# Work moved between stages and engines of a diffusion layer: two feature tiles, value groups and low parts

**Profiler page.** How to read it: one execution, slowest core, us unless ns; L and a number is a source line. 1 busy time by engine, 2 the same in 40 slices (tenths; PEclk the granted TensorE clock), 3 DMA queues, 4 the chain that set the end, 5 groups by cost and what they waited for, 6 DMA issues and landing times. The chain is left out here.

```text
span 3690.1 us, 47623 instructions
## 1 busy us (share of the span) xinstructions
PE 3142.2 (85%) x15281; PEld 2073.2 (56%) x15281; DVE 2621.4 (71%) x5938; ACT 1070.7 (29%) x1912; POOL 1960.5 (53%) x1770
## 2 busy tenths in 40 slices
PE   6875999698979896576588999989999899999994
PEld 4654446465433333455466666666667666666663
DVE  2328787796657778988687777767777677776446
ACT  4621244464110011577122222222222122222112
POOL 0002655354338884543554667666766666665442
PEclk9987999898989998889799999999999999999997
DMA  9342876677759983599987999999999999999996
GB/s 332 136 144 75 274 260 227 197 230 250 285 193 339 328 311 126 206 377 329 375 305 280 383 393 394 403 364 378 394 399 387 360 384 380 387 374 368 367 348 240
DMA packets 408633, 1133.04 MB, mean 307 GB/s; under 512 B 34040, under 2 KB 125432, under 8 KB 408368
## 3 DMA queue, kind: packets, MB, share of 16 engines
q0 software_dynamic: 221184, 805.40, 58.7%
q1 hardware_dynamic: 170880, 314.44, 23.8%
q10 hardware_dynamic: 16432, 11.50, 1.0%
HBM read 1077.51 MB, written 53.71 MB: 307 GB/s over the span
## 5 line engine op out<-in xcount | busy, mean ns | idle before, releaser
L2443 POOL DMA_INDIRECT exp_value_row<-in_v_rows,exp_v_id x512 | 615.0, 1201 | 260.8 <-issue 153.9
L2435 POOL DMA_INDIRECT edge_row<-in_u_rows,edge_u_id x424 | 469.0, 1106 | 353.7 <-DVE edge_dot L2494 158.8
L2494 DVE CUSTOM_DVE_ANT_0 edge_row<-edge_row,edge_x 128x1024 f32<-128x1024 f32 x424 | 517.2, 1220 | 178.7 <-DMA edge_row<-in_u_rows,edge_u_id 137.6
L384 POOL DMA_INDIRECT ahead_row<-in_u_rows,keep_expert_id x256 | 326.5, 1275 | 339.8 <-DVE keep_dot L394 277.6
L2340 PE MATMUL exp_o_ps<-exp_v_hi,exp_w_hi 128*128 128x512 f32 x1024 | 343.9, 419 | 128.9 <-DVE keep_acc L2555 122.1
L2325 PE MATMUL exp_a_ps<-exp_xT_hi,exp_u_hi 128*128 128x512 f32 x1024 | 410.7, 401 | 19.1 <-DVE exp_u_lo L2463 9.8
L2555 DVE TENSOR_TENSOR keep_acc<-exp_o_ps,keep_acc 128x1024 f32<-128x1024 f32 x256 | 311.5, 1220 | 156.5 <-PE exp_o_ps L2340 119.2
L2325 PE MATMUL exp_a_ps<-exp_xT_lo,exp_u_hi 128*128 128x512 f32 x1024 | 403.1, 394 | 0.3 <-issue 0.3
L2325 PE MATMUL exp_a_ps<-exp_xT_hi,exp_u_lo 128*128 128x512 f32 x1024 | 402.0, 393 | 0.4 <-issue 0.2
L394 DVE CUSTOM_DVE_ANT_0 ahead_row<-ahead_row,ahead_x 128x1024 f32<-128x1024 f32 x256 | 304.9, 1221 | 86.5 <-DMA ahead_row<-in_u_rows,keep_expert_id 83.1
L2340 PE MATMUL exp_o_ps<-exp_v_lo,exp_w_hi 128*128 128x512 f32 x1024 | 331.2, 406 | 0.0
(11 more groups left out here) (402 smaller groups left out, 5355.0 us busy)
## 6 DMA issues: line engine op xcount, KB each, us to landing
exp_v_raw<-in_v_rows SPq DMA_DIRECT2D x128, 512.0 KB
edge_u_raw<-in_uT SPq DMA_DIRECT2D x128, 512.0 KB
exp_g_raw<-scratch_g SPq DMA_DIRECT2D x128, 256.0 KB
scratch_g<-place_grid SPq DMA_DIRECT2D x3, 8192.0 KB, 57.2
proj_ctx_mod_slab<-in_w_mod SPq DMA_DIRECT2D x8, 2048.0 KB, 15.5
heads_early_room<-in_w_in SPq DMA_DIRECT2D x10, 1024.0 KB, 10.7
mod_slab<-in_w_mod SPq DMA_DIRECT2D x4, 2048.0 KB, 19.4
queries_slab<-in_w_q SPq DMA_DIRECT2D x4, 2048.0 KB, 37.5
```

What stands on the lines that cost most here:

```text
L384: nc.gpsimd.indirect_dma_start(out=ahead.row[:, n % KEY_RING, :], out_offset=None, in_=io["u_rows"], in_offset=bass.IndirectOffsetOnAxis(a ...
L2435: nc.gpsimd.indirect_dma_start(out=row, out_offset=None, in_=io["u_rows"], in_offset=bass.IndirectOffsetOnAxis(ap=u_id[:, parity, j:j + 1] ...
L2443: nc.gpsimd.indirect_dma_start(out=value_row[:, 4 * (j % 2) + t, :], out_offset=None, in_=io["v_rows"].rearrange("a b n -> (a b) n"), in_o ...
L2494: nc.vector.tensor_tensor_reduce(out=row, in0=row, in1=x, scale=1.0, scalar=0.0, op0=ALU.mult, op1=ALU.add, accum_out=dot[:, parity, j:j + ...
```

**Starting point.**

| | before |
|---|---|
| median time | 3698.86 us |
| profiled execution | 3691.97 us, span 3690.1 us |
| PE, DVE busy | 3142.2 us (85%), 2621.4 us (71%) |
| ACT, POOL busy | 1070.7 us (29%), 1960.5 us (53%) |
| DMA | 1133.04 MB, mean 307 GB/s |
| granted TensorE clock, mean | 0.937 of full speed |

**Computes.**

```python
def mixing_inputs(x, mod, norm_w, w_in):
    h = modulate(rmsnorm(x, norm_w), mod[:, 0], mod[:, 1])
    q, k, v, xr, yr = split(h @ w_in)            # 5 x 512 columns
# attention (heads A), and RG-LRU (heads B) over xr, yr:
def bidir_rglru(xr, yr, h0, conv_w, conv_b, ...):
    xc = centred_depthwise_conv(xr, conv_w, conv_b)   # 4 taps
    # gates r, i = sigmoid(xc @ blocks); a = exp(8 r log_sigmoid(lam))
    # scans forward and backward; y = (h_f + h_b) * gelu(yr)
def peer_ffn(x, w_q, sub_keys, u, v):
    q = x @ w_q                                  # 8 heads, 2 halves
    s = q @ sub_keys                             # 128 keys a half
    # top 16 a half, best 16 sums: 128 of 16,384 experts a token, weights g
    act = gelu(einsum('cd,ced->ce', x_c, u[e_c]))
    return einsum('ce,ced->cd', g * act, v[e_c])
```

**Modification.** Three things move. First, while the context's routing runs, TensorE makes feature tiles 0 and 1 of the latent projection's first slab; ScalarE writes them to `front`, which lies in the room of `v`, and the convolution reads them there. Second, the value groups of the latent routing are given to its eight parts by a table (8, 8, 8, 8, 6, 4, 4 and the rest behind the last scores; before, 8 to a part until the fifty were used), and GpSimd gathers fewer of them with each pair of units in the second half. Third, in mode "keys" the low part of `v` is computed by GpSimd, ahead of its fifth and its ninth key gather, and no longer by VectorE.

```diff
+FRONT_TILES = 2
 # projection_and_rg_lru
+            if front is not None:
+                pe.sem_inc(made, FRONT_TILES)
             for a in range(SLABS):
                 for slot in range(SLOTS_PER_SLAB):
                     if a:
                         gate_products(a - 1, slot)
-                    features(a, slot)
+                    if front is None or a or slot >= 2 * FRONT_TILES:
+                        features(a, slot)
...
-            act.sem_inc(taken, 2)
+            act.sem_inc(taken, 2 if front is None else 2 + FRONT_TILES)
...
-            for slot in range(SLOTS_PER_SLAB):
+            for slot in range(0 if front is None else 2 * FRONT_TILES, SLOTS_PER_SLAB):
                 copy_features(0, slot)
...
+                x = fused[:, X0 + ct, :] if front is None or ct >= FRONT_TILES else front[:, ct, :]
 # routing
+    VALUES_IN_PART = {(0, 1): 8, (1, 0): 8, (1, 1): 8, (2, 0): 8, (2, 1): 6, (3, 0): 4, (3, 1): 4}
...
+                        taken = VALUES_IN_PART.get((a, c), 0) // 4 + (ct < VALUES_IN_PART.get((a, c), 0) % 4)
...
-                            if k == KD // 2 - 1 and (a or c):
-                                values(1)
+                            if k == KD // 2 - 1:
+                                values(taken // 2)
...
-                        if a or c:
-                            values(1)
+                        values(taken - taken // 2)
...
+            pe.wait_ge(q_ready, 4 * C * SLABS)
+            if front is not None:
+                pe.wait_ge(*early.loaded(0, 0))
+                for ct in range(FRONT_TILES):
+                    for k in range(KD):
+                        for c, (at, width) in enumerate(LAT.chunks):
+                            last = nc.tensor.matmul(q_ps[2 * ct + c][:, 0:width], early.slab(0, 0)[:, k, ct * P:(ct + 1) * P],
+                                                    h2T[:, k, at:at + width], start=(k == 0), stop=(k == KD - 1))
+                    last.then_inc(front_made, 1)
+                pe.wait_ge(front_taken, FRONT_TILES)
             pe.wait_ge(ids_ready, 1)
-            pe.wait_ge(q_ready, 4 * C * SLABS)
...
+            if front is not None:
+                for ct in range(FRONT_TILES):
+                    act.wait_ge(front_made, ct + 1)
+                    for c, (at, width) in enumerate(LAT.chunks):
+                        last = nc.scalar.activation(front[:, ct, at:at + width], q_ps[2 * ct + c][:, 0:width], ACT.Copy)
+                    last.then_inc(front_taken, 1)
...
-                values(2)
+                values(2 if unit < UNITS // 2 else 0)
 # experts, GpSimd
-                for what, j, n, t in moves:
+                low_at = {4: 0, 8: 1} if mode == "keys" else {}
+                for step, (what, j, n, t) in enumerate(moves):
+                    if step in low_at:
+                        e = low_at[step]
+                        pool.wait_ge(v_hi_ready, 2 * r + e + 1)
+                        pool.sem_inc(passed, 1)
+                        nc.gpsimd.tensor_tensor(v[parity][1][:, e, :], v_raw[:, e, :], f32(v[parity][0][:, e, :]),
+                                                ALU.subtract).then_inc(v_ready, 1)
 # experts, VectorE
                 def split_v(e):
-                    if not last:
+                    if not last and mode != "keys":
                         split(v[parity][1][:, e, :], v_raw[:, e, :], v[parity][0][:, e, :], v_hi_ready, v_ready, 2 * r + e)
```

More of the change, by code:

```diff
@@ L536, in load_half, with projection_and_rg_lru @@
       .then_inc(early.slab_in[a % early.count][n], 16)
-def projection_and_rg_lru(nc, io, keep, g, hT, fused, v, early, ahead=None, units=(), spare=None):
+def projection_and_rg_lru(nc, io, keep, g, hT, fused, v, early, ahead=None, units=(), spare=None, front=None):
     w_mod = io["w_mod"].rearrange("(j p) n -> p j n", p=P)
@@ L853, in convolve @@
                 tap_col = lambda n: cols[:, n, ct:ct + 1]
-                c.link(nc.vector.tensor_scalar(fused[:, ct, :], fused[:, X0 + ct, :], tap_col(2), tap_col(4),
+                x = fused[:, X0 + ct, :] if front is None or ct >= FRONT_TILES else front[:, ct, :]
+                c.link(nc.vector.tensor_scalar(fused[:, ct, :], x, tap_col(2), tap_col(4),
                                                ALU.mult, ALU.add))
@@ L858, in convolve @@
                     c.link(nc.vector.scalar_tensor_tensor(
-                        fused[:, ct, lo:hi], fused[:, X0 + ct, lo + shift:hi + shift], tap_col(tap),
+                        fused[:, ct, lo:hi], x[:, lo + shift:hi + shift], tap_col(tap),
                         fused[:, ct, lo:hi], ALU.mult, ALU.add))
@@ L1420, in load, with routing @@
         sp.dma_start(self.keysT[:, :, :], io["keysT"]).then_inc(self.keys_in, 16)
-def routing(nc, io, keep, g, h2T, scratch, routes, ahead=None, val=None, early=None, queries=None):
+def routing(nc, io, keep, g, h2T, scratch, routes, ahead=None, val=None, early=None, queries=None, front=None):
     first, second, weight = routes
@@ L1486, in routing @@
         ids_turned = s.sem("ids_turned")
+        front_made = s.sem("front_made")
+        front_taken = s.sem("front_taken")
         own = s.sem("own_vector")
@@ L2580, in body, with finish @@
                     add_tile(1, DENSE_TILES - 1)
-            walk(dve, body)
+            def finish(k):
+                if isinstance(k, int) and k < 0:
+                    dve.wait_ge(v_ready, 2 * FIRST)
+            walk(dve, body, finish)
 EARLY_TILES = 3
@@ L2736, in program @@
                     early.hold(e)
-                    routing(nc, io, keep, CTX, featT, scratch, routes, ahead=ahead, early=early)
+                    v = e.sb("v", [P, LAT.tiles, SLAB])
+                    front = v[:, 0:2 * FRONT_TILES, :].rearrange("p (c i) n -> p c (i n)", i=2)
+                    routing(nc, io, keep, CTX, featT, scratch, routes, ahead=ahead, early=early, front=front)
                     with Scope(nc, "heads") as h:
                         fused = h.sb("fused", [P, K0 + 4, LAT.tokens])
-                        v = h.sb("v", [P, LAT.tiles, SLAB])
                         units = range(CONTEXT_GATHER * SLOTS)
                         projection_and_rg_lru(nc, io, keep, LAT, featT, fused, v, early, ahead, units[:PROJECTION_DOTS],
-                                              spare=[keep["acc"][:, n, :] for n in range(3)])
+                                              spare=[keep["acc"][:, n, :] for n in range(3)], front=front)
                         attention(nc, io, keep, LAT, fused, v, featT, early, ahead,
```

**After the run.** Run time went up by 1.8%.

The changed kernel takes 3768.85 us, the median of 9 runs (3748.9 to 3774.24), beside 3699.69 us (3676.65 to 3710.68, 10 runs, the three of the first table among them) for the kernel before on the same chip. The ratio is 1.0179, with a 95% interval of 1.0152 to 1.0206: slower, well clear of the noise, though the interval leaves open whether by a full 2%.

A forecast was written before the change was run, and what follows sets the result against it. The prediction took different engines to bound the kernel where the change acts and summed each part alone: 3699 - 1 (feature tiles) - 2 (value groups) + 17 (low parts) = 3713 us. It stated 3711 us, range 3678 to 3732.

The forecast's parts named there:

- within 0.5%: Whole kernel: time within 0.5% of the kernel before, chance 0.48, beside faster 0.15 and slower 0.37.
- the sum: Whole kernel: early feature tiles, value groups and low parts added to the time before, 3699 - 1 - 2 + 17 = 3713 us.
- low-parts term: Eight rounds, low parts on GpSimd: net 2 to 3 us lost a round, 15 to 20 us in all.
- two stalls of nearly 3 us: Each of eight rounds: VectorE waits for keys 4 and 8, gathered late behind GpSimd's waits and subtractions.
- 2.3 us saved: Each of eight rounds: VectorE loses two subtractions of 1.22 us on TensorE's path, worth up to 2.3 us.
- The step that failed: Eight rounds: two stalls of nearly 3 us against up to 2.3 us saved, put at 2 to 3 us lost a round.
- The early feature tiles: Latent projection: 28 us of TensorE work moves into a 35 us idle stretch but returns as waits; 0 to 2 us gained.
- The value groups: Latent routing: four groups behind the last scores free 8 us of TensorE, VectorE takes half; 0 to 4 us gained.
- The other side: GpSimd's gathers land in time, all 8 x 2.4 us come off, routing gives 4: 3675 us; chance of faster 0.15.

**Why the prediction was wrong.**

The forecast was 3711 us, in a range of 3678 to 3732, and "within 0.5%" as the likeliest case; the kernel went to 3768.85 us, 1.8% slower. The direction of the sum (a loss, from the low parts) was right, its size was not. Its low-parts term was also smaller than its own parts: two stalls of nearly 3 us less 2.3 us saved are about 3.5 us a round, 28 us in all, where 2 to 3 us and 15 to 20 us were written down. That would have given about 3724 us, and the stated 3711 us is 2 us below the sum's 3713 without a reason. Neither slip makes up the difference.

**Main cause.** GpSimd's subtraction of the low parts, placed ahead of the fifth and the ninth key gather of a round, costs it all. With the low parts back on VectorE and everything else kept, the kernel took 3676.35 us, 0.997 of the kernel before on that chip (3682.91 us); with them on GpSimd it took 3745.45 us, 1.0168 of the kernel before on another (3684.07 us). The period of the eight rounds went from 28.9 to 39.1 us. Three things add up, each measured by a kernel that has it alone or leaves it out:

- the waits for the high parts, which keep GpSimd from gathering a round ahead: 33.0 us a round and 3700.3 us with the waits kept and the subtractions on VectorE, so 4.1 us a round;
- the work: 30.8 us a round and 3693.23 us with the subtraction put behind all gathers of the round, so 1.9 us a round, though VectorE had two instructions less;
- the place: with the same waits, but each subtraction behind the four gathers it had stood before, 35.4 us a round and 3721.24 us; moved ahead of them, as the change has it, 39.1 us. The single costs would give 34.9 us, near the 35.4. The last 3.7 us a round, 24 us in all, are the subtraction standing in front of gathers for which VectorE is already waiting.

**The step that failed: the size of the loss per round.** It was forecast as two stalls of VectorE of nearly 3 us each, less 2.3 us saved there, a net of 2 to 3 us a round. Measured were 10.2 us. In the round that was looked at, the stalls for keys 4 and 8 (the fifth and the ninth gather) were 3.67 and 3.44 us, with two shorter ones of 0.48 and 0.39 us behind them: 8.0 us. With 4.4 us for a term that was left out (below) and 2.3 us saved that is 10.1 us. From the start of a gather's issue to its dot it took 5.8 to 6.7 us, not the 3 to 4 us that I took for issue and landing, and the subtraction took up to 3.37 us and not 2.4. The trace of the kernel before already pointed to a longer time: the first gather of these rounds and its dot, for which VectorE stood waiting, are 7.8 us apart.

```profile
1780.80 0.96 POOL L2435 DMA_INDIRECT exp_value_row<-in_u_rows,edge_u_id  x1 [0.83 <-POOL edge_u_id L2412]
...
1788.62 1.23 DVE L2494 CUSTOM_DVE_ANT_0 exp_value_row<-exp_value_row,edge_x 128x1024 f32<-128x1024 f32 x1 [18.84 <-DMA exp_value_row<-in_u_rows,edge_u_id]
```

**The term that was left out: VectorE is held while GpSimd subtracts.** I counted 2.3 us a round as saved on VectorE. But in the trace a dot or a subtraction that meets GpSimd's subtraction lasts 3.41 us instead of 1.22, twice a round: 4.4 us lost against 2.3 us saved. The same stretch is seen when no wait is left in the way, with the subtraction last in the round, so it is the work itself. There the two lost 2.1 us net by this sum, and 1.9 us a round were measured. The Trainium skill says why, on the page "SBUF — State Buffer", section "Who interferes with whom": a VectorE instruction with two inputs in SBUF and a GpSimd instruction that reads SBUF take turns on a shared read port, and the later one blocks. The trace agrees, with both sides paying: GpSimd's subtraction took 2.35 us at the least and 3.37 us where it began behind a VectorE dot, and the next dot, begun at 1903.68 us, ended at 1907.09, 1.1 us behind the subtraction's end at 1906.01. Here, moving the subtractions from VectorE to GpSimd was no relief for VectorE.

**The early feature tiles: right.** I wrote that 28 us of feature products moved into an idle stretch would come back as waits, first for the first convolution and then for the third and fourth gates, for 0 to 2 us gained. TensorE stood 17.1 us and 8.2 us there, and with these tiles alone the kernel took 3681.22 us, a ratio of 0.9987 (0.9968 to 1.0007), so a gain of this size can be neither confirmed nor ruled out. The projection itself took 1.6 to 3.4 us longer. TensorE was busy nearly all the time in that stage before (98.2 of 99 us from 401 to 500 us), and still it was not what set the stage's start: the convolution comes behind sixteen dots whose gathered rows arrive at one in about 2 us (twelve dots from 375.1 to 398.0 us in the kernel before).

**The value groups: right in sign in their stage, too small in size.** Forecast were 0 to 4 us. The latent routing took 443.0 and 445.6 us in the two traces with the groups as before, and 433.0 to 438.1 us in the six with the groups spread, 9.5 us less in the changed kernel. In the whole time two kernels that differ in them alone are 5 us apart, which their runs cannot tell from none. I held that VectorE would take up half of what TensorE gave up, and that GpSimd's later gathers would delay the hit products. Instead VectorE's wait for hits fell from 32.1 to 20.2 us. No run separates the two halves of this part (TensorE's table and GpSimd's fewer gathers), so which of them did it stays open.

**The other side.** The strongest case against the loss, 3675 us, needed the gathers to land in time. Even where they do (the subtractions last in the round, VectorE waiting for no row from 1840 to 2000 us), the kernel took 3693.23 us: 10 us more than the kernel before on that chip instead of some 24 less, and 17 us more than with the low parts on VectorE.

**What stays open.** In both traces of the changed kernel the latent projection begins 3 to 7 us later than in the six others (366.1 and 366.8 us against 359.4 to 362.9), and the lag is already there in the context's attention and output projection, ahead of any changed line. From 165 to 200 us the granted clock is 0.61 and 0.59 in these two traces and 0.69 to 0.79 in the others; why it is lower there, no run tells. The lag is about a tenth of the loss at most (7.4 of 69 us).

**What to carry to other kernels.**

An engine that takes its instructions in order and issues gathers ahead is a buffer of time: a new instruction put into its queue, with a wait for something made late, takes away the lead of everything behind it (here 4.1 us a round for the wait alone). If it must be there, put it behind the last gather that somebody will wait for in that round, and count its own duration as added to their landing. Before elementwise work with two SBUF inputs is moved from VectorE to GpSimd, look for a place in the profile where both run such instructions at once, and count VectorE's stretched one, not GpSimd's idle time. And a lead that one engine gains is worth only as much as the next wait of its consumers allows: look for the first point at which it needs another engine.

**What the runs showed of the hardware that I had not expected.**

One 128x1024 fp32 subtraction on GpSimd (2.35 us at the least) made a VectorE instruction with two SBUF inputs last 3.41 us instead of 1.22, in the change twice a round; in the pairs looked at, whichever began second was the one that grew. The issue of a gather on GpSimd grew as well: 0.94 us each while VectorE stood waiting for a row (1908 to 1911 us in the changed kernel), mostly 1.4 to 2.0 us while it ran dots (1.44, 1.45, 1.96 and 1.98 us from 1862 to 1870 us in the kernel before). No run isolates that. And single costs did not add up: 4.1 and 1.9 us a round alone, 10.2 together; with the subtractions moved behind the gathers it was 6.5, so it was the order in one queue that turned a duration into a latency.
